# Two job positions in a matmul interleaving table, and a load that moves from one engine's DMA queue to another's

**Profiler page.** How to read it: one execution, slowest core, us unless ns; L and a number is a source line. 1 busy time by engine, 2 the same in 40 slices (tenths; PEclk the granted TensorE clock), 3 DMA queues, 4 the chain that set the end, 5 groups by cost and what they waited for, 6 DMA issues and landing times. The chain is left out here.

```text
span 2275.3 us, 53119 instructions
## 1 busy us (share of the span) xinstructions
PE 2201.2 (97%) x22026; PEld 2017.2 (89%) x22026; DVE 1262.6 (55%) x2503; ACT 812.2 (36%) x1512; POOL 280.2 (12%) x430
## 2 busy tenths in 40 slices
PE   7999999999999999999999899999999989999997
PEld 6998988888888888999999887787998878999997
DVE  6344555555555554378888357766135443654454
ACT  5334333333433333222222435455223322433442
POOL 0000000000000000011100334411314331000000
PEclk9999999999999999999999989999999999999999
DMA  4321221212122121388775523321669975445564
GB/s 152 103 79 62 64 78 58 69 54 68 61 72 78 50 92 55 104 290 279 227 252 189 190 83 95 90 78 50 200 229 308 319 256 178 146 147 178 185 201 138
DMA packets 139396, 318.92 MB, mean 140 GB/s; under 512 B 28074, under 2 KB 56852, under 8 KB 138132
## 3 DMA queue, kind: packets, MB, share of 16 engines
q1 hardware_dynamic: 98212, 216.10, 29.9%
q0 software_dynamic: 17040, 55.63, 7.2%
q10 hardware_dynamic: 23904, 43.79, 5.6%
HBM read 277.70 MB, written 46.06 MB: 142 GB/s over the span
## 5 line engine op out<-in xcount | busy, mean ns | idle before, releaser
L209 PE MATMUL acc<-xh,w_hi 128*128 128x272 f32 x2944 | 654.2, 303 | 3.1 <-DVE w_lo L175 2.1
L209 PE MATMUL acc<-xh,w_lo 128*128 128x272 f32 x2944 | 609.8, 289 | 0.0
L209 PE MATMUL acc<-xl,w_hi 128*128 128x272 f32 x2944 | 609.0, 288 | 0.0
L209 PEld LDWEIGHTS acc<-xh,w_hi 128*128 128x128 f32 x2944 | 459.6, 189 | 62.3 <-issue 49.8
L209 PEld LDWEIGHTS acc<-xl,w_hi 128*128 128x128 f32 x2944 | 463.8, 189 | 0.0
L209 PEld LDWEIGHTS acc<-xh,w_lo 128*128 128x128 f32 x2944 | 461.7, 189 | 0.0
L175 DVE TENSOR_TENSOR w_lo<-w_raw,w_hi 128x1024 fp32r<-128x1024 f32 x174 | 212.4, 1223 | 236.3 <-ACT w_hi L168 234.4
L168 ACT ACTIVATE w_hi<-w_raw 128x1024 fp32r<-128x1024 f32 x198 | 208.9, 1056 | 353.5 <-PE acc L209 231.0
L1335 DVE SCALAR_TENSOR_TENSOR b_C<-b_rows,b_pos_s,b_C 128x512 f32<-128x512 f32 x240 | 162.4, 745 | 0.0
L1040 PEld LDWEIGHTS rbank<-m 64*64 64x64 f32 x3840 | 120.2, 135 | 26.1 <-issue 12.6
L1040 PE MATMUL rbank<-m 64*64 64x64 f32 x3840 | 132.3, 220 | 5.6 <-ACT m L797 5.6
(11 more groups left out here) (474 smaller groups left out, 3435.1 us busy)
## 6 DMA issues: line engine op xcount, KB each, us to landing
w_raw<-in_w_all SPq DMA_DIRECT2D x168, 512.0 KB, 3.6
b_rows<-in_cmp_rows SPq DMA_DIRECT2D x128, 256.0 KB, 3.7
m_w<-in_w_mo SPq DMA_DIRECT2D x42, 512.0 KB, 3.9
w_raw<-in_w_mo SPq DMA_DIRECT2D x42, 512.0 KB, 3.9
w_raw<-in_w_all ACTq DMA_DIRECT2D x20, 512.0 KB, 6.2
tmp_uT<-ub ACTq DMA_DIRECT2D x35, 272.0 KB, 3.7
d_ring<-in_sel_k SPq DMA_DIRECT2D x64, 128.0 KB, 4.0
d_ring<-in_sel_k POOLq DMA_DIRECT2D x64, 128.0 KB, 4.3
```

Of the source, the lines that this page charges most:

```text
L209: ins = self.nc.tensor.matmul(acc[:, c, 0:HALF], w[:, k % KH, :], x[:, k, c * HALF:(c + 1) * HALF], start=(k == 0 and m == 0), stop=(k == ...
```

**Starting point.**

- time, median of 3 runs: 2276.4 us (2274.15 to 2276.95)
- profiled execution: time, span: 2276.95 us, 2275.3 us
- TensorE matmul busy: 2201.2 us, 97% of the span
- VectorE busy: 1262.6 us, 55%
- ScalarE busy: 812.2 us, 36%
- GpSimd busy: 280.2 us, 12%
- mean granted TensorE clock: 0.986

**Computes.**

```python
xn = rms_norm(x, norm_in)
u = jnp.einsum('btd,dc->btc', xn, w_in)
u_a, u_b, u_m = jnp.split(u, [A_COLS, A_COLS + B_COLS], axis=-1)
o_a, S_new, shift_new = rwkv7_mixer(u_a, u_prev0, S0, mu_shift, w0, w_up, a0, a_up,
                                    k_k, k_a, r_k, gn_w, gn_b)
...
o_b = (o_b * jax.nn.silu(g_b.astype(f32))).astype(x.dtype)
gate_a, gate_b = jnp.split(jax.nn.sigmoid(u_m.astype(f32)), 2, axis=-1)
merged = gate_a * (o_a @ w_pa) + gate_b * (o_b @ w_pb)
h = x + merged.astype(x.dtype) @ w_o
```

**Change tried.** Two things. In `PAIR_JOBS` the gap ahead of the jobs G1 and G3 goes from 1 to 0; since the gaps are scaled to the pieces of a pair, the places of the other jobs shift too. And the two 1 MB loads of mixer A's output, issued by ScalarE at the place `X_LOWER_FREE`, are issued by SyncE instead, at the first job whose place is not before it, with the same wait ahead of them.

```diff
 PAIR_JOBS = [
     ("N", 1, 1, "dve", 1), ("NT", 2, 1, "dve", 0), ("bk_tok0", 0, 1, "act", 1), ("mean", 3, 1, "dve", 0),
     ("D2", 1, 1, "act", 0), ("DT2", 2, 1, "dve", 0), ("bk_tok1", 0, 1, "act", 1),
-    ("G0", 3, 1, "dve", 0), ("G1", 0, 1, "dve", 1),
+    ("G0", 3, 1, "dve", 0), ("G1", 0, 1, "dve", 0),
     ("D4", 1, 1, "act", 0), ("DT4", 2, 1, "dve", 0), ("var", 3, 1, "act", 1),
-    ("G2", 0, 1, "dve", 0), ("G3", 3, 1, "dve", 1),
+    ("G2", 0, 1, "dve", 0), ("G3", 3, 1, "dve", 0),
...
+            o_loaded = False
             for job in order:
+                if place[job] >= X_LOWER_FREE and not o_loaded:
+                    sp.wait_ge(W.half_done, PROJECTED - 2)
+                    for j in range(2):
+                        sp.dma_start(o_raw[:, 4 * j:4 * j + 4, 0:SEQ], A["oaT"][4 * j:4 * j + 4].rearrange("c p n -> p c n"))\
+                            .then_inc(oa_in, 16)
+                    o_loaded = True
...
-            o_highs, merge_gates, o_loads = [0], [0], [0]
+            o_highs, merge_gates = [0], [0]
...
-            def o_load(j):
-                act.wait_ge(W.half_done, PROJECTED - 2)
-                act.dma_start(o_raw[:, 4 * j:4 * j + 4, 0:SEQ], A["oaT"][4 * j:4 * j + 4].rearrange("c p n -> p c n"))\
-                    .then_inc(oa_in, 16)
...
-                    at_o_load = X_LOWER_FREE if o_loads[0] < 2 else LATER
-                    if min(at_load, at_high, at_evac, at_o, at_gate, at_o_load) > upto:
+                    if min(at_load, at_high, at_evac, at_o, at_gate) > upto:
                         return
-                    if at_o_load <= min(at_load, at_high, at_evac, at_o, at_gate):
-                        o_load(o_loads[0])
-                        o_loads[0] += 1
-                    elif at_load <= min(at_high, at_evac, at_o, at_gate):
+                    if at_load <= min(at_high, at_evac, at_o, at_gate):
```

**Forecast.** TensorE was taken to bound the RWKV stage, with matmul work unchanged. The terms 5.6 + 5 + 3 - 5 - 3 - 0.5 came to about +5 us, so 2281.5 us, range 2275 to 2288 us.

**Outcome.** Run time went up by 0.64%.

The changed kernel is slower: 2293.03 us median of 4 runs (2291.99 to 2296.85) against 2276.68 us of 4 runs (2274.15 to 2277.81); the ratio is 1.0064, 95% interval 1.0048 to 1.008. Its profiled execution took 2289.94 us and has a span of 2288.3 us, 13.0 us over the 2275.3 us of before, at the same mean granted clock (0.986).

A forecast was written before the change was run, and what follows sets the result against it.

The forecast's parts named there:

- credit for fewer interruptions of the pieces: RWKV pairs: two fewer interruptions of the fp32r pieces each, at 0.2 us, 16 of them, -3 us.
- the stall behind var: RWKV stage: G matmuls wait for ScalarE's eviction of var in seven pairs, +5 us.
- stall of G behind bk_tok1: RWKV stage: G matmuls wait about 0.7 us for ScalarE's eviction of bk_tok1, eight times, +5.6 us.
- S3 right behind U3: RWKV pairs: rescaled places put both jobs on one place; S3 waits 0.45 us for U3's eviction, +3 us.
- a piece between Tt and W1T: Seven full RWKV pairs: rescaled places put a piece there, removing W1T's 0.7 us wait, -5 us.
- credit of 0.5 us for ScalarE's freed time: Moved load frees ScalarE of 0.97 us of issue where TensorE hardly waits for it; allowed -0.5 us.
- the forecast's other side: Sample stage: earlier last split removes the 4.8 us merge wait, 2277 us; chances 0.37 within 0.2%, 0.10 faster.

The follow-up runs named there:

- load alone: Only the load of mixer A's output moved from ScalarE's to SyncE's queue, against the kernel before: ratio 1.0003, median 2280.95 us of 12 runs.
- table alone: Only the two gaps ahead of G1 and G3 set to 0, load left on ScalarE's queue, against the kernel before: ratio 1.0042, median 2289.55 us.

**Why the kernel got slower, and by more than forecast.**

**The main cause.** The RWKV stage is bound by TensorE, and the two gaps of 1 had held a piece of the projection (12 matmuls, 1.50 us) between a job that fills a PSUM bank and the G matmuls that need the same bank next (the job bk_tok1 and G0/G1, the job var and G2/G3). With the gaps at 0 the jobs stand back to back, and TensorE stands still while ScalarE empties the bank: 0.85 us a pair behind bk_tok1 and 0.94 us behind var. The proof is the run in which only the banks of four jobs were exchanged, with every job at the same place: the two waits (12.3 us in the list) were gone, the period of a pair fell from 101.95 to 100.13 us, and the kernel was as fast as before (ratio 0.9991, 0.9978 to 1.0005). From the first bk_tok1 to the last var the stage took 785.5 us before, 797.0 us with the change and 783.4 us with the banks exchanged, so the two stalls are worth 13.6 us; the other places that moved give 2.0 us back. The Trainium skill, PSUM — Partial Sum Buffer, section "Summary: rules for kernel authors", advises that a matmul which runs while PSUM is read should target a different bank (or at least a different quadrant). The trace of the run with exchanged banks agrees: there G starts at 554.79 us, and ScalarE reads the bank of bk_tok1 from 554.90 us on while G's matmuls run. Where both need one bank, the wait between them costs 0.85 to 0.94 us here.

**The direction and both stalls were foreseen; the sizes failed.** The forecast said slower, 2281.5 us with a range of 2275 to 2288, for this reason. The time was 2293.03 us. The steps that failed are sizes of terms: above all the credit for fewer interruptions of the pieces (0.40 us a pair forecast, 0.15 us measured) and the stall behind var (0.70 us forecast, 0.94 us measured). Four of the five terms erred to the same side. A full pair cost 1.48 us more, where the terms of the forecast come to 0.75 us; over the whole stage they come to 5.6 us (5.6 + 5 + 3 - 5 - 3), and the stage grew by 11.6 us:

| step, us a pair | forecast | measured, start to start |
|---|---|---|
| stall of G behind bk_tok1 | +0.70 | +0.85 |
| stall of G behind var | +0.70 | +0.94 |
| S3 right behind U3, whose eviction it needs | +0.45 | +0.41 |
| a piece between Tt and W1T, which needs Tt's eviction | -0.70 | -0.57 |
| two interruptions of the pieces fewer | -0.40 | -0.15 |
| sum | +0.75 | +1.48 |

**The stalls were priced by the idle time that the wait list shows.** That list counts from the modelled end of the last matmul, and the forecast took its 0.7 us. The price of a stall is the start-to-start distance with it, less the distance of the same two jobs without it: 1.37 - 0.52 us and 1.89 - 0.95 us. For var the eviction is also a longer one (0.69 us, not the 0.60 us it was taken for).

**The credit for fewer interruptions was mostly not there.** The forecast took 0.1 us for entering a run of pieces and as much for leaving it, 0.2 us for each interruption, and booked 3 us for 16 of them; the 0.1 us for leaving stood on no row. Before, one piece stood between bk_tok1 and G, in the timeline of TensorE:

```profile
554.60 0.60 PE L1023 MATMUL rbank<-ident,BK 128*128 128x128 f32 x4
...
556.63 1.16 PE L1049 MATMUL rbank<-KR,BK 64*128 64x128 f32 x16
...
561.34 1.02 PE L1003 MATMUL rbank<-Ei,headmean 128*128 128x512 f32 x2
...
563.80 1.16 PE L1049 MATMUL rbank<-KR,BK 64*128 64x128 f32 x16
```

That is 2.03 us from start to start. In the run with other banks the same jobs stand side by side, 0.52 us apart. The difference, 1.51 us, is the plain length of a piece (0.75 us for a half in the middle of a run). For var and G (the last two rows) it is 2.46 us against 0.95 us, again 1.51 us. So these two interruptions cost nothing beyond the piece itself, and taking them out gave nothing. A gain of 0.21 us came from one other place, where zw and Tt moved together (2.82 us apart with a piece between them, now 1.11 us), and 0.06 us was lost where a piece now parts Q2 and S_out, which had followed each other.

**S3 behind U3, and Tt before W1T.** In each pair the job S3 needs the eviction of the job U3, and W1T needs that of Tt. That the rescaled places would put S3 on U3's place and take Tt and W1T apart was right. U3 to S3 took 2.07 us with a piece between them and takes 0.98 us now, 1.09 us less where a free piece would have given 1.50 us: a price of 0.41 us, and moving S3 alone by one place gave 0.40 us back. Tt to W1T took 1.84 us with the stall and takes 2.77 us with a piece in between; less the piece's 1.50 us that is 1.27 us, a gain of 0.57 us and not 0.70.

U3 (L1120) and S3 (L1127), before and then after:

```profile
620.16 0.43 PE L1120 MATMUL rbank<-S,m 128*64 128x128 f32 x2
...
622.23 0.34 PE L1127 MATMUL rbank<-UV,BKtok 128*64 128x64 f32 x4
```

```profile
626.23 0.43 PE L1120 MATMUL rbank<-S,m 128*64 128x128 f32 x2
627.21 0.34 PE L1127 MATMUL rbank<-UV,BKtok 128*64 128x64 f32 x4 [0.54 <-DVE UV L711]
```

Before, zw, then Tt and W1T on one place:

```profile
591.76 1.18 PE L979 MATMUL rbank<-lora,wup 64*128 64x272 f32 x4
...
594.58 1.15 PE L1040 MATMUL rbank<-m 64*64 64x64 f32 x32
596.42 1.15 PE L1040 MATMUL rbank<-m 64*64 64x64 f32 x32 [0.70 <-ACT m L797]
```

After, zw, Tt and W1T, with a piece between the last two:

```profile
597.10 1.18 PE L979 MATMUL rbank<-lora,wup 64*128 64x272 f32 x4
598.21 1.15 PE L1040 MATMUL rbank<-m 64*64 64x64 f32 x32
...
600.98 1.15 PE L1040 MATMUL rbank<-m 64*64 64x64 f32 x32
```

**The last pair was not worked out at its own places.** The forecast gave it both stalls and the credit for two interruptions, together 1.0 us. It has 24 pieces and not 36, so there the rounding falls otherwise: it grew by 2.24 us (76.50 to 78.74 us from `mean` to `mean`), with a new wait of 0.8 us of the job W2a (L1112) and one more of S behind U (0.47 us) beside the stalls of the others. Together: 0.47 us in the first pair, which has no var, 8.84 us in the next six and 2.24 us in the last make 11.6 us, which is how much later the last var job starts, counted from the first bk_tok1 (785.46 us before, 797.02 us after).

**The moved load was rightly taken as near to nothing.** The credit of 0.5 us for ScalarE's freed time did not come; alone, the load gave a ratio of 1.0003 (0.9989 to 1.0016). The wait of 4.8 us ahead of the first merge matmuls, which the forecast's other side would have had vanish, stayed: it hangs on the order of VectorE's work, in which the selection stands ahead of the last split. The timeline of VectorE with the load alone, from the first to the last step of the selection and then the split:

```profile
1822.81 0.19 DVE L2556 TENSOR_TENSOR d_score<-d_bank,d_selc 128x33 f32<-128x33 f32 x1
...
1830.13 0.18 DVE L2567 TENSOR_SCALAR d_mb<-d_rank 128x33 f32<-128x33 f32 x1
...
1831.00 0.69 DVE L2510 TENSOR_TENSOR xl<-x_plain,xh 128x512 fp32r<-128x512 f32 x1
```

But the moved load is not free everywhere. The wait was 4.8 us with the load alone, 5.1 us with the whole change, where ScalarE waited 0.43 us for the data, and 5.7 us in the kernel with exchanged banks and S3 one place later, where it waited 1.06 us. The load now stands in SyncE's queue behind the loads of the sample stage, and how late it lands differs from kernel to kernel: up to 0.9 us here.

**The rest, from 11.6 us to the 16 us of the medians, goes for the most part with the granted clock of the few runs behind them.** The profiled pair of executions differs by 13.0 us, 11.6 us of it in the RWKV stage; of the other 1.4 us, 0.3 us is the wait ahead of the merge matmuls and the remainder was not traced. All runs of one kernel scatter with their mean granted clock: 29 runs of the kernel before lie between 2269.55 us (0.988) and 2284.32 us (0.983), and a straight line through time and clock gives 1.8 us for each 0.001. The four runs behind the changed kernel's median had clocks of 0.982 and 0.983, the profiled one of the kernel before 0.986. Over all runs the two kernels hardly differ in it (0.981 to 0.987 in 21 runs of the changed kernel, mean 0.9843; 0.981 to 0.988 in 29 runs of the one before, mean 0.9847), so the change is not seen to lower the clock; the medians of these runs, 2291.25 and 2278.21 us, differ by 13.0 us. Read off such lines at a clock of 0.985, the kernels take:

| kernel | runs | us at clock 0.985 | against before | period of a full pair | first bk_tok1 to last var, against before |
|---|---|---|---|---|---|
| before | 29 | 2277.6 | | 100.48 | |
| load alone | 12 | 2277.9 | +0.3 | 100.48 | 0.0 |
| table alone | 6 | 2289.4 | +11.8 | 101.95 | +11.6 |
| whole change | 21 | 2289.9 | +12.3 | 101.95 | +11.6 |
| whole change, other banks | 10 | 2275.7 | -1.9 | 100.13 | -2.0 |
| the same, S3 one place later | 10 | 2272.2 | -5.4 | 99.73 | -4.8 |

With the clock taken out, what the stage says and what the total time says agree within 0.7 us. The 21 runs of the whole change include the four of its median. The lines are fits, those of the shorter rows to few runs, and a fit does not prove that the clock is the cause of the scatter. Why the chip grants a clock of 0.982 in one run and of 0.988 in another of the same kernel is left open.

**What to carry to other kernels.**

Where one engine is the bottleneck and small jobs are woven into its long work, look for each job at who held its PSUM bank last, and whether a piece of other work stands between the two: if not, either put one there or give the job another bank. Price a stall, and a gap that closes, by the distance from start to start in the timeline, once with it and once without, not by the idle time in the list of waits. Where places are computed from a scaled and rounded sum, taking out one gap moves all other jobs. So list which pairs of jobs newly share a place, in the odd last round too.

**What the runs showed of the hardware.**

Going from small fp32 matmuls to fp32r matmuls and back can cost nothing beyond the work itself: a piece slipped between bk_tok1 and G, or between var and G, lengthened the stretch by 1.51 us, its own length. Between zw and Tt the same piece lengthened it by 1.71 us (2.82 - 1.11 us). So the price of an interruption depends on the two jobs and has to be read for each.

The granted clock differs from run to run in stretches that the change does not touch. From 30 to 50 us, ahead of every job of the table, the view of windows shows (us, busy time of the engines, then the granted clock, DMA share, GB/s) for the kernel before and for the table alone:

```profile
30.00:50.00 20.00, 20.00 (x159) 20.00 (x159) 20.00 (x29) 11.44 (x17) 0.00 (x0) 0.99 0.17 53
```

```profile
30.00:50.00 20.00, 20.00 (x147) 20.00 (x147) 20.00 (x29) 11.46 (x17) 0.00 (x0) 0.90 0.19 53
```

TensorE is busy all of the 20 us in both, and gets through 159 matmuls in one and 147 in the other. The difference lies at the start of the stretch. TensorE had stood idle for 6.7 us ahead of the first projection matmuls (at 27.56 us before, at 28.29 us with the table alone). The clock was 0.50 from 24 to 30 us before and from 22 to 32 us with the table alone, so in both it went on at the lower level after TensorE was at work again. The same view from 32 to 34 us, before and then the table alone:

```profile
32.00:34.00 2.00, 2.00 (x19) 2.00 (x18) 2.00 (x4) 0.69 (x2) 0.00 (x0) 1.00 0.26 31
```

```profile
32.00:34.00 2.00, 2.00 (x11) 2.00 (x10) 2.00 (x4) 0.40 (x1) 0.00 (x0) 0.51 0.00 0
```

The Trainium skill, TensorE: Matmul & The Clock Gate, section "What's actually happening", knows two states, 1.2 and 2.4 GHz; the stretches of lower clock in these traces are all at half speed, which agrees. In the run of the table alone the first `mean` started 3.3 us later than in the whole change (252.47 against 249.13 us), though the matmuls up to there are the same; from there to the last `mean` both took 690.46 us. A difference of a few us between two single executions is thus no sign of a change, while the length of a stage at full clock repeats to 0.01 us.
